# Mixture-of-experts outputs added onto the residual rows in DRAM instead of being gathered by the last pass

## Chip, cores and metric

One core of one Trainium2 chip. The metric is the device time of one execution in microseconds, and lower is better.

## What is computed

One decoder layer for 1024 prompt tokens and 32 sample tokens (T = 1056, D = 1024): a matrix memory and sliding-window attention in parallel, merged onto the residual rows, then a mixture of experts, and a last RMSNorm. In the mixture each token goes to the two best of 8 experts of one of 4 groups, with the gates as weights; every expert is a gated network of width 256. Cut to what the change touches:

```
def expert(args):
    xb, e = args
    return (jax.nn.silu(xb @ w_gate_e[e]) * (xb @ w_up_e[e])) @ w_down_e[e]
...
out = jnp.zeros((n_tok + 1, d), jnp.float32).at[row_tok].add(ys.astype(jnp.float32) * row_w[:, None])
...
x = x + f.reshape(b, t, D_MODEL)
...
y_prompt = _rmsnorm(xp, norm_final)
y_sample = _rmsnorm(xs, norm_final)
```

## The kernel before

Everything is written out by hand for five engines that meet at semaphores: SyncE (`sp`, in the profile SPq) issues most loads and stores, GpSimd (`gp`, POOL) the indirect transfers, ScalarE (`act`) high parts of weights and activations, VectorE (`ve`, DVE) low parts, TensorE (`pe`) products of high and low parts, three for each.

After the merge, the residual rows stand in `x2` and are written to DRAM as `x2_d` (in the profile x_scratch). The normalised rows are in `h2_d` (h_scratch). **Routing** on DVE ranks each token among those of its expert. One matmul with one-hot matrices turns that into `idx`, an integer table of 128 rows by NBLK = 48 blocks, one block for each of 32 experts and 16 for overflow. Part 0 tells which token row a block's partition reads. Part 1 tells where its output goes in `ys_d` (ys_scratch, 2 x 1056 rows). Unused partitions hold an index out of bounds, which a transfer leaves out. `slot` tells each token where its two outputs will be.

**The expert stage** runs over 32 experts, two to a loop iteration (the buffers of the two are called `par` 0 and 1):

- SyncE loads three 1 MB weight blocks an expert into six staging buffers (`next_weights`, L698); each load waits until DVE has split the block that was there (`w_lo`).
- GpSimd gathers the rows of expert e + 4 (`gather`, L2311): copy the index column, wait for it, issue; then it stores the output of expert e (`store_y`, L2323): wait for ScalarE's copy (`e_yc`), copy the index column `dxs` (L2325), wait for it, issue the indirect store (L2328).
- ScalarE copies the output from PSUM to `yo[par]` (`y_out`), which needs the store of two experts before to have landed (`st_y[par]`).
- PE runs gate, transposes, up, and the down product of the expert before.

The first four of the nine residual tiles are loaded into `xr` at the end of this stage (`x_again`, L725), behind the last weights on SyncE. Overflow blocks are skipped when no expert has more than 128 tokens; none has with these inputs.

**The final pass** starts when the last stores have landed (`m_end`). For each of nine tiles of 128 tokens (the last has 32) GpSimd gathers two sets of rows `y1`, `y2` from `ys_d` (L2374), DVE multiplies each with its weight and adds it to `xr` (L2199), ScalarE squares and sums (L1532), DVE makes the mean, GpSimd the reciprocal root (L2380), DVE the normalised rows (L2210), SyncE stores them (L748). Four buffers `xr` take turns, so the load of tile t + 4 waits for the store of tile t.

```
            def store_y(e, par):
                gp.wait_ge(e_yc, E(e))
                gp.tensor_copy(dxs[par][:, :], column(1, e)).then_inc(e_dx, 1)
                gp.wait_ge(e_dx, e + 1)
                gp.sem_inc(carry[2], 1)
                gp.indirect_dma_start(out=ys_d, out_offset=bass.IndirectOffsetOnAxis(ap=dxs[par][:, 0:1], axis=0),
                                      in_=yo[par][:, :], in_offset=None, bounds_check=2 * T - 1,
                                      oob_is_err=False).then_inc(st_y[par], 16)
```

Of the kernel before, what the change touches and what calls it, by code (L numbers as in the profile page):

```python
# [14 lines left out]
F32 = mybir.dt.float32  # L15
# [55 lines left out]
def build(nc, x_prompt, x_sample, state_C, state_n, state_m, cache_k, cache_v, w_in, b_if, norm_mix,  # L71
# [11 lines left out]
    ys_d = nc.dram_tensor("ys_scratch", (2 * T, D), F32, kind="Internal").ap()  # L83
# [17 lines left out]
    with ctx:  # L101
# [124 lines left out]
        with s3:  # L226
            a3 = lambda n, s, dt=F32: alloc(s3, n, s, dt)
            s3b = ExitStack()
            with s3b:
                b3 = lambda n, s, dt=F32: alloc(s3b, n, s, dt)  # L230


                b3("pad3", [128, 2 * NBLK + 4 * NT + 2 * NOVER + 32])
                tng = b3("tng", [128, D])
                tt = [b3(f"tt{i}", [128, D]) for i in range(2 * NX)]
                tin, tmo = tt[0::2], tt[1::2]
                mixT = b3("mixT", [128, KT, T])
                sgt = [b3(f"sgt{i}", [128, T]) for i in range(2)]
                tmp3 = b3("tmp3", [128, NC])

        s4 = ExitStack()
        with s4:
            a4 = lambda n, s, dt=F32: alloc(s4, n, s, dt)
            idx = a4("idx", [128, 2, NBLK], I32)
            slot = a4("slot", [128, 2, NT], I32)
# [3 lines left out]
            with s4a:  # L249
# [7 lines left out]
                emp = b4("emp", [128, 2, NBLK])  # L257
                cmp8 = b4("cmp8", [128, NE, 8])

                b4("rest", [128, 3 * D - 2 * NT * 128 - 2 * NBLK - 8 * NE])  # L260
# [195 lines left out]
        f_y = [sem(f"f_y{i}") for i in range(NX)]  # L456
        f_a = sem("f_a")
# [57 lines left out]
        def LXF(t):  # L515

            return 16 * ((NT - 1 - t % NX) // NX + 1) + 16 * (t // NX + 1)
# [34 lines left out]
        def _(sp):  # L552
# [169 lines left out]
            def x_again(t):  # L722
                if t >= NX:
                    sp.wait_ge(st_f[t % NX], 16 * (t // NX))
                sp.dma_start(xr[t % NX][0:rows(t), :], x2_d[tok(t), :]).then_inc(ld_x[t % NX], 16)  # L725

            for t in range(NX):
                x_again(t)
# [475 lines left out]
        def _(act):  # L1204
# [323 lines left out]
            for t in range(NT):  # L1528
                act.wait_ge(f_a, t + 1)
                if t >= 1:  # L1530
                    act.wait_ge(n_sq, NT + t)
                act.activation(squares[0:rows(t), :], xr[t % NX][0:rows(t), :], ACT.Square,  # L1532
# [4 lines left out]
        def _(ve):  # L1537
# [503 lines left out]
            for k in range(2):  # L2041
# [4 lines left out]
            ov, incl, base, seen = (cnt[:, k, :] for k in range(4))  # L2046
            ve.tensor_reduce(ov, cmp8[:, :, :], AX.X, ALU.add)
            slv = lambda k: sl[:, k, :]
            r_, b_, q_, rr, blk, t0, mq, place = (slv(k) for k in range(8))
# [4 lines left out]
            ve.tensor_tensor_scan(seen, onesf[:, 0:NE], R[:, NT, :], 0.0, ALU.mult, ALU.add)  # L2054
# [3 lines left out]
            ve.tensor_tensor(seen, seen, R[:, NT, :], ALU.subtract)  # L2058
# [22 lines left out]
            ve.tensor_reduce(place, ro, AX.X, ALU.add)  # L2081
# [5 lines left out]
            ve.tensor_tensor(place, place, r_, ALU.add)  # L2087
            ve.drain()
            ve.scalar_tensor_tensor(out=t0.rearrange("p (k t) -> p k t", k=2), in0=place.rearrange(
                "p (k t) -> p k t", k=2), scalar=1.0, in1=bc(C("valid"), [128, 2, NT], 1), op0=ALU.add, op1=ALU.mult)  # L2090
            ve.drain()
            ve.tensor_tensor(OB[:, :, 1, :], OB[:, :, 0, :], bc(t0, [128, 2 * NT, NBLK], 2), ALU.mult)
# [5 lines left out]
            ve.tensor_copy(slot[:, :, :].rearrange("p k t -> p (k t)"), place)  # L2098
# [15 lines left out]
            ve.tensor_scalar(emp[:, :, :], found, 0.0, big[:, 0:1], ALU.is_equal, ALU.mult)  # L2114
            ve.drain()
            ve.scalar_tensor_tensor(out=idx[:, :, :], in0=found, scalar=-1.0, in1=emp[:, :, :],
# [76 lines left out]
            for t in range(NT + 1):  # L2193
                if t < NT:
                    n, x = rows(t), xr[t % NX]
                    ve.wait_ge(ld_x[t % NX], LXF(t))
                    ve.wait_ge(f_y[t % NX], 32 * (t // NX + 1))
                    for k, y in enumerate((y1, y2)):
                        i_ = ve.scalar_tensor_tensor(out=x[0:n, :], in0=y[t % NX][0:n, :],  # L2199
                                                     scalar=wgt[0:n, k, t:t + 1], in1=x[0:n, :],  # L2200
                                                     op0=ALU.mult, op1=ALU.add)
                        if k == 0:
                            ve.drain()
                    i_.then_inc(f_a, 1)
                if t >= 1:
                    u, n, x = t - 1, rows(t - 1), xr[(t - 1) % NX]
# [5 lines left out]
                if t < NT:  # L2212
                    ve.wait_ge(n_sq, NT + t + 1)
                    ve.tensor_scalar(msq[0:rows(t), t:t + 1], ssum[0:rows(t), t:t + 1], 1.0 / D, EPS,
                                     ALU.mult, ALU.add).then_inc(n_ms, 1)
# [3 lines left out]
        def _(gp):  # L2219
# [88 lines left out]
            def column(k, e):  # L2308
                return idx[:, k, e:e + 1] if isinstance(e, int) else idx[:, k, bass.ds(e, 1)]

            def gather(e, par):  # L2311
# [3 lines left out]
                gp.tensor_copy(ixs[par][:, :], column(0, e)  # L2315
# [27 lines left out]
            with gp.Fori(0, NE // 2 - 2) as i:  # L2343
                gather(2 * i + 4, 0)
                store_y(2 * i, 0)
                gather(2 * i + 5, 1)
                store_y(2 * i + 1, 1)
            store_y(NE - 4, 0)
            store_y(NE - 3, 1)
            store_y(NE - 2, 0)  # L2350
            store_y(NE - 1, 1)
            any_ = gp.value_load(ovt[0:1, 0, 0:1], min_val=0, max_val=1)
            with gp.If(any_ > 0):
                with gp.Fori(0, NOVER) as j:
                    used_ = gp.value_load(ovt[0:1, 0, bass.ds(j, 1)], min_val=0, max_val=1)
                    with gp.If(used_ > 0):
                        gather(j + NE, 0)
                        store_y(j + NE, 0)
# [9 lines left out]
            for t in range(NT + 2):  # L2368
                if t < NT:
                    n = rows(t)  # L2370
                    if t >= NX:
# [5 lines left out]
                if t >= 2:  # L2377
                    u, n = t - 2, rows(t - 2)
                    gp.wait_ge(n_ms, NT + u + 1)
                    gp.tensor_tensor(rstd[0:n, u:u + 1], msq[0:n, u:u + 1], mhalf[0:n, 0:1], ALU.pow  # L2380
                                     ).then_inc(n_rs, 1)
# [71 lines left out]
```

## Time and profile before

| | us |
|---|---|
| median of 3 runs (lowest, highest) | 2076.52 (2073.69, 2081.66) |
| the profiled execution | 2079.63 |
| its span | 2077.9 |
| expert stage, first store issued to last | 1715.4 to 2014.7 |
| final pass, last landing to the span's end | 2018.0 to 2077.9 |
| busy: PE, DVE, ACT, POOL | 1835.9, 860.3, 694.8, 338.0 |

Busy times are sums over the span, so they say little of one stage. Tables by stretch, waits and the time from a transfer's issue to its landing are read for the two stages apart. A digit of the page's second part is the busy share of a fortieth of the span, here 52 us.

### The profile page before, as it was taken

The page shows a single profiled execution, that of the slowest core. Times are in us where ns is not written, and L with a number is a line of the kernel's source. Part 1 is how long each engine was busy: PE and PEld are TensorE (multiplying, and loading weights), DVE is VectorE, ACT ScalarE, POOL GpSimd, SP SyncE. Part 2 cuts the span into 40 slices and gives each one's busy share as a digit, 9 for nine tenths or more (in the row PEclk, how much of TensorE's full clock was granted, in tenths as well). Part 3 has the DMA queues.
Part 4 walks back from the last instruction along what each step waited for, and adds up shares of the span by engine and source line. Part 5 has one row for each costly group of instructions (what it writes and reads, how often), then busy time and mean ns, then how long its engine had stood idle before and what let it go on. Part 6 is the DMA issues. An engine that isn't in the chain of part 4 may idle for free.

```text
span 2077.9 us, 33412 instructions
## 1 busy us (share of the span) xinstructions
PE 1835.9 (88%) x12613; PEld 1709.1 (82%) x12614; DVE 860.3 (41%) x1550; ACT 694.8 (33%) x1209; POOL 338.0 (16%) x285
## 2 busy tenths in 40 slices
PE   5999999999999799999999986989999559999960
PEld 4888997997998799889988965989999559999860
DVE  5422222222222001344444445233432569988856
ACT  4322222222221122222323233122202328888841
POOL 3001101101002000000000014000001117765534
PEclk8989999999999899999999986999999869999995
DMA  5033602503405423242222124241422449999967
GB/s 170 1 102 74 116 21 82 109 21 88 104 19 90 98 80 113 79 134 78 80 70 66 51 81 170 92 155 56 154 75 102 167 151 367 376 373 370 362 230 265
DMA packets 150939, 280.26 MB, mean 135 GB/s; under 512 B 44300, under 2 KB 114252, under 8 KB 138524
## 3 DMA queue, kind: packets, MB, share of 16 engines
q1 hardware_dynamic: 112848, 210.67, 30.5%
q0 software_dynamic: 19088, 48.79, 8.1%
q10 hardware_dynamic: 18912, 19.47, 3.2%
q8 instruction: 71, 1.16, 0.2%
q14 instruction: 20, 0.16, 0.0%
HBM read 227.46 MB, written 69.70 MB: 143 GB/s over the span
## 4 chain that ended last, share of the span: by engine, by line
PE 77%; DMA 9%; DVE 5%; issue 4%; ACT 3%; SPq 1%; POOL 1%; DVEq 0%; POOLq 0%; ACTq 0%; PEldq 0%
PE pb L764 17%; PE pb L765 16%; PE pb L766 16%; DMA stg<-in_w_gate_e 6%; PE pw L956 3%; PE pq L976 3%; PE pb L964 2%; PE pw L871 2%; PE pw L764 1%; PE pw L765 1%; PE pw L766 1%; PE pw L860 1%; PE pq L844 1%; PE pq L838 1%; ACT aTh L1212 1%
## 5 line engine op out<-in xcount | busy, mean ns | idle before, releaser
L764 PE MATMUL pb<-aTh,wlo 128*128 128x352 f32 x1152 | 386.0, 335 | 22.5 <-issue 8.9
L764 PE MATMUL pb<-whi,aTl 128*128 128x256 f32 (+1 forms) x1296 | 378.2, 292 | 22.8 <-ACT zo L1212 14.8
L766 PE MATMUL pb<-aTh,whi 128*128 128x352 f32 x1152 | 377.8, 328 | 0.0
L765 PE MATMUL pb<-aTl,whi 128*128 128x352 f32 x1152 | 377.5, 328 | 0.0
L765 PE MATMUL pb<-wlo,aTh 128*128 128x256 f32 (+1 forms) x1296 | 368.2, 284 | 0.0
L766 PE MATMUL pb<-whi,aTh 128*128 128x256 f32 (+1 forms) x1296 | 366.1, 282 | 0.0
L764 PEld LDWEIGHTS pb<-whi,aTl 128*128 128x128 f32 (+1 forms) x1296 | 235.4, 182 | 38.8 <-issue 21.0
L1547 DVE TENSOR_TENSOR wlo<-stage,whi 128x2048 fp32r<-128x2048 f32 x74 | 169.3, 2288 | 230.4 <-ACT whi L1212 229.9
L764 PEld LDWEIGHTS pb<-aTh,wlo 128*128 128x128 f32 x1152 | 223.5, 194 | 27.3 <-issue 20.6
L766 PEld LDWEIGHTS pb<-whi,aTh 128*128 128x128 f32 (+1 forms) x1296 | 236.4, 182 | 1.0
L765 PEld LDWEIGHTS pb<-wlo,aTh 128*128 128x128 f32 (+1 forms) x1296 | 235.2, 181 | 2.1
L765 PEld LDWEIGHTS pb<-aTl,whi 128*128 128x128 f32 x1152 | 223.8, 194 | 0.0
L766 PEld LDWEIGHTS pb<-aTh,whi 128*128 128x128 f32 x1152 | 222.7, 193 | 0.0
L1212 ACT ACTIVATE whi<-stage 128x2048 fp32r<-128x2048 f32 x74 | 141.3, 1911 | 141.8 <-PEq L1075 55.9
L1547 DVE TENSOR_TENSOR aTl<-stg,aTh 128x2048 fp32r<-128x2048 f32 x64 | 146.3, 2289 | 16.9 <-ACT aTh L1212 16.7
L1212 ACT ACTIVATE aTh<-stg 128x2048 fp32r<-128x2048 f32 x64 | 121.9, 1920 | 14.2 <-DMA stg<-in_w_up_e 8.1
L1356 ACT ACTIVATE Pm<-Sm,nmx 128x256 f32<-128x256 f32 x128 | 64.0, 501 | 170.0 <-DVE nmx L1797 170.0
L1212 ACT ACTIVATE zo<-pb 128x256 f32<-128x256 f32 (+1 forms) x90 | 34.5, 383 | 248.6 <-PE pb L766 223.4
L2268 POOL DMA_DIRECT2D o_scratch<-ot x8 | 4.3, 538 | 545.8 <-DVE ot L1818 545.8
L764 PE MATMUL pw<-whi,xl 128*128 128x256 f32 x256 | 74.2, 290 | 2.6 <-DVE xl L2139 2.6
L764 PE MATMUL pw<-aTh,xl 128*128 128x256 f32 x256 | 73.0, 285 | 0.0
L765 PE MATMUL pw<-wlo,xh 128*128 128x256 f32 x256 | 72.6, 284 | 0.0
(369 smaller groups left out, 3077.4 us busy)
## 6 DMA issues: line engine op xcount, KB each, us to landing
stg<-in_w_down_e SPq DMA_DIRECT2D x32, 1024.0 KB, 14.1
stage<-in_w_in SPq DMA_DIRECT2D x30, 1024.0 KB, 5.4
stage<-in_w_gate_e SPq DMA_DIRECT2D x16, 1024.0 KB, 13.5
stage<-in_w_up_e SPq DMA_DIRECT2D x16, 1024.0 KB, 14.3
stg<-in_w_gate_e SPq DMA_DIRECT2D x16, 1024.0 KB, 14.4
stg<-in_w_up_e SPq DMA_DIRECT2D x16, 1024.0 KB, 15.2
zt_scratch<-zo ACTq DMA_DIRECT2D x80, 128.0 KB, 1.7
zg_scratch<-go ACTq DMA_DIRECT2D x48, 176.0 KB, 1.9
```

Source lines behind the costliest of these rows:

```text
L764: pe.matmul(out, ll, rh, start=first, stop=False)
L765: pe.matmul(out, lh, rl, start=False, stop=False)
L766: return pe.matmul(out, lh, rh, start=False, stop=last)
L838: mm = pe.matmul(qc, qT[:, d, tok(c)], Ce[:, d, :], start=(d == 0), stop=(d == 1))
L844: mm = pe.matmul(qc, qTm[:, d, b, :], sC[:, b, d, :], start=(b == 0 and d == 0), stop=(b == NB - 1 and d == 1))
L871: mm = pe.matmul(pw[:, d, 0:MD + 1], kwb[:, b, d * 128:(d + 1) * 128], v1[0:TS, NT - 1, :], start=True, stop=True)
L956: mm = pe.matmul(pw[:, u % 2, c0:c0 + 128], q, kk[lo:lo + AD, gp, :], start=True, stop=True)
L964: mm = pe.transpose(AB[u % 2][:, (2 * e + half) * 128:(2 * e + half + 1) * 128], Pm[u % 2][:, e, half * 128:(half + 1) * 128], ident)
L976: mm = pe.matmul(pq[:, g % 2, jj * 128:(jj + 1) * 128], PTs[u % 2][:, 2 * e + half, :], vv[:, gp * 128:(gp + 1) * 128], start=(half == 0), ...
L1212: return act.activation(out, in_, ACT.Copy, scale=scale)
L1356: i_ = act.activation(Pm[u % 2][:, e, :], Sm[u % 2][:, e, :], ACT.Exp, bias=nmx[:, h:h + 1], accum_out=den[:, h:h + 1])
L1547: ve.tensor_tensor(WL[sl], stg[st][:, :], WH[sl].bitcast(F32), ALU.subtract).then_inc(w_lo, 1)
```

## The change

Each output row is multiplied by its weight when ScalarE takes it out of PSUM, and the store adds it onto the token's row in `x2_d`. The one-hot matmul now yields the weight of each block row (`wsl`) in place of the destination, and the token index serves for both gather and store. As a token's two experts add to the same row, each store waits until the one before has landed. `ys_d`, `slot`, `y1` and `y2` go. The final pass loads nine tiles into nine buffers `xr`, all after `m_end`; the load of the norm's weights `gE` moves to the place where the first four tiles were loaded.

```diff
@@ experts, final pass: buffers
+                gE = c4("gE", [128, D])
...
-                xr = [c4(f"xr{i}", [128, D]) for i in range(NX)]
...
-                gE = d4("gE", [128, D])
-                y1 = [d4(f"y1{i}", [128, D]) for i in range(NX)]
-                y2 = [d4(f"y2{i}", [128, D]) for i in range(NX)]
+                xr = [d4(f"xr{i}", [128, D]) for i in range(NT)]
@@ SyncE
-            for t in range(NX):
-                x_again(t)
+            sp.dma_start(gE[:, :], norm_final.unsqueeze(0).to_broadcast([128, D])).then_inc(ld_n, 16)
...
             sp.wait_ge(m_end, 1)
-            sp.dma_start(gE[:, :], norm_final.unsqueeze(0).to_broadcast([128, D])).then_inc(ld_n, 16)
+            for t in range(NT):
+                sp.dma_start(xr[t][0:rows(t), :], x2_d[tok(t), :]).then_inc(LXF(t)[0], 16)
             for t in range(NT):
                 sp.wait_ge(f_o, t + 1)
                 dst = yp[tok(t), :] if t < NPT else ys_out
-                sp.dma_start(dst, xr[t % NX][0:rows(t), :]).then_inc(st_f[t % NX], 16)
-                if 1 <= t <= NT - NX:
-                    x_again(t + NX - 1)
+                sp.dma_start(dst, xr[t][0:rows(t), :]).then_inc(st_f[t % NX], 16)
@@ ScalarE
                 act.wait_ge(st_y[par], k * 16 + 16)
-                copy(yo[par][:, :].rearrange("p (a n) -> p a n", a=2), pq[:, :, :]).then_inc(e_yc, 1)
+                copy(yo[par][:, :].rearrange("p (a n) -> p a n", a=2), pq[:, :, :],
+                     scale=wsl[:, e:e + 1] if isinstance(e, int) else wsl[:, bass.ds(e, 1)]).then_inc(e_yc, 1)
@@ VectorE, routing
-            ve.tensor_tensor(RO[:, :, :, :], O[:, :, :, :], seen.unsqueeze(1).unsqueeze(1).to_broadcast(
-                [128, 2, NT, NE]), ALU.mult)
...
-            ve.tensor_reduce(place, ro, AX.X, ALU.add)
+            ve.tensor_tensor(wv, wgt[:, :, :], bc(C("valid"), [128, 2, NT], 1), ALU.mult)
...
-            ve.tensor_tensor(OB[:, :, 1, :], OB[:, :, 0, :], bc(t0, [128, 2 * NT, NBLK], 2), ALU.mult)
+            ve.tensor_tensor(OB[:, :, 1, :], OB[:, :, 0, :], bc(wv.rearrange("p k t -> p (k t)"), [128, 2 * NT, NBLK], 2), ALU.mult)
...
+            ve.tensor_copy(wsl[:, :], found[:, 1, :])
@@ VectorE, final pass
-                    n, x = rows(t), xr[t % NX]
-                    ve.wait_ge(ld_x[t % NX], LXF(t))
-                    ve.wait_ge(f_y[t % NX], 32 * (t // NX + 1))
-                    for k, y in enumerate((y1, y2)):
-                        i_ = ve.scalar_tensor_tensor(out=x[0:n, :], in0=y[t % NX][0:n, :],
-                                                     scalar=wgt[0:n, k, t:t + 1], in1=x[0:n, :],
-                                                     op0=ALU.mult, op1=ALU.add)
...
+                    ve.wait_ge(n_sq, NT + t + 1)
+                    ve.tensor_scalar(msq[0:rows(t), t:t + 1], ssum[0:rows(t), t:t + 1], 1.0 / D, EPS,
+                                     ALU.mult, ALU.add).then_inc(n_ms, 1)
@@ GpSimd
-            def store_y(e, par):
+            def store_y(e, par, before):
                 gp.wait_ge(e_yc, E(e))
-                gp.tensor_copy(dxs[par][:, :], column(1, e)).then_inc(e_dx, 1)
+                gp.wait_ge(st_y[1 - par], before)
+                gp.sem_inc(carry[2], 1)
+                gp.tensor_copy(dxs[par][:, :], column(e)).then_inc(e_dx, 1)
                 gp.wait_ge(e_dx, e + 1)
                 gp.sem_inc(carry[2], 1)
-                gp.indirect_dma_start(out=ys_d, out_offset=bass.IndirectOffsetOnAxis(ap=dxs[par][:, 0:1], axis=0),
-                                      in_=yo[par][:, :], in_offset=None, bounds_check=2 * T - 1,
-                                      oob_is_err=False).then_inc(st_y[par], 16)
+                gp.indirect_dma_start(out=x2_d, out_offset=bass.IndirectOffsetOnAxis(ap=dxs[par][:, 0:1], axis=0),
+                                      in_=yo[par][:, :], in_offset=None, bounds_check=T - 1,
+                                      oob_is_err=False, compute_op=ALU.add).then_inc(st_y[par], 16)
...
             gp.sem_inc(m_end, 1)
-            for t in range(NT + 2):
-                if t < NT:
-                    n = rows(t)
-                    if t >= NX:
-                        gp.wait_ge(f_a, t - NX + 1)
-                    for k, y in enumerate((y1, y2)):
-                        gp.indirect_dma_start(out=y[t % NX][0:n, :], out_offset=None, in_=ys_d,
-                                              in_offset=bass.IndirectOffsetOnAxis(ap=slot[0:n, k, t:t + 1], axis=0),
-                                              bounds_check=2 * T - 1).then_inc(f_y[t % NX], 16)
...
+            for u in range(NT):
+                n = rows(u)
+                gp.wait_ge(n_ms, NT + u + 1)
+                gp.tensor_tensor(rstd[0:n, u:u + 1], msq[0:n, u:u + 1], mhalf[0:n, 0:1], ALU.pow).then_inc(n_rs, 1)
```

GpSimd in the second half of a loop iteration of the expert stage, before the change (what an instruction waits for stands in brackets; st_y0 and st_y1 are the landings of stores of even and odd experts):

```order
L2315 COPY ixs<-idx 128x1
L2319 DMA xg<-h_scratch,ixs 128x1024 [waits e_ix]
L2325 ISA [waits e_yc]
L2325 COPY dxs<-idx 128x1
L2326 REGISTER_ALU
L2328 DMA ys_scratch<-yo,dxs 2112x1024 [waits e_dx]
```

The same place with the change:

```order
L2286 COPY ixs<-idx 128x1
L2290 DMA xg<-h_scratch,ixs 128x1024 [waits e_ix]
L2296 REGISTER_ALU [waits e_yc]
L2298 ISA [waits st_y0]
L2298 COPY dxs<-idx 128x1
L2299 REGISTER_ALU
L2301 DMA x_scratch<-yo,dxs 1056x1024 [waits e_dx]
```

The wait for the landing of the store before stands ahead of the copy of the index column, and with it ahead of everything that GpSimd issues later.

SyncE behind the last weights, before the change, and the start of the final pass:

```order
L725 DMA xr<-x_scratch 128x1024 x4
L744 DMA gE<-in_norm_final 128x1024 [waits m_end]
L748 DMA out<-xr 128x1024 [waits f_o] x2
L725 DMA xr<-x_scratch 128x1024 [waits st_f0]
L748 DMA out<-xr 128x1024 [waits f_o]
```

With the change:

```order
L719 DMA gE<-in_norm_final 128x1024
L736 DMA xr<-x_scratch 128x1024 [waits m_end]
L736 DMA xr<-x_scratch 128x1024 x7
L736 DMA xr<-x_scratch 32x1024
L740 DMA out<-xr 128x1024 [waits f_o] x8
L740 DMA out<-xr 32x1024 [waits f_o]
```

All nine loads stand behind `m_end`, and none waits for a store of the final pass.

## Rows read from the trace of the kernel before

**Rows 1.** The page: DMA in 40 slices; chain that ended last by engine
```profile
DMA  5033602503405423242222124241422449999967
...
PE 77%; DMA 9%; DVE 5%; issue 4%; ACT 3%; SPq 1%; POOL 1%; DVEq 0%; POOLq 0%; ACTq 0%; PEldq 0%
```
**Rows 2.** Busy time by stretch: us, each engine, PE clock, DMA share, GB/s
```profile
1750.00:1800.00 50.00, 50.00 (x367) 47.16 (x366) 46.42 (x43) 42.21 (x42) 37.34 (x22) 1.00 1.00 377
...
1850.00:1900.00 50.00, 48.36 (x349) 45.16 (x349) 44.75 (x42) 42.24 (x42) 32.56 (x21) 1.00 0.98 370
...
2000.00:2020.00 20.00, 10.94 (x68) 9.33 (x66) 5.39 (x6) 4.79 (x7) 5.92 (x7) 0.91 0.21 81
2020.00:2078.00 58.00, 0.00 (x0) 0.00 (x0) 35.10 (x36) 10.34 (x18) 26.45 (x26) 0.50 0.73 265
```
**Rows 3.** Chain that ended last, 1905 to 1935: start, us, what
```profile
1912.71 16.42 DMA stg<-in_w_gate_e
...
1931.11 2.37 DVE aTl L1547
```
**Rows 4.** The stores' line: ns min/median/max, first and last start; time to landing
```profile
L2328 POOL DMA_INDIRECT ys_scratch<-yo,dxs x32: 975/2529/2989, 1715.4 to 2014.7; - x32
...
DMA to landing us min/median/max: 3.2/9.5/11.3
```
**Rows 5.** DMA issues from 1700 to 1830: median us to landing
```profile
ys_scratch<-yo,dxs POOLq DMA_INDIRECT x12, 10.8
```
**Rows 6.** DMA from 1830 to 1990: rate; queue, packets, MB, share; issues
```profile
DMA packets 11429, 58.31 MB, mean 364 GB/s; under 512 B 3240, under 2 KB 3240, under 8 KB 5386
...
q0 software_dynamic: 4628, 8.80, 14.3%
...
ys_scratch<-yo,dxs POOLq DMA_INDIRECT x16, 8.7
xg<-h_scratch,ixs POOLq DMA_INDIRECT x15, 8.9
```
**Rows 7.** GpSimd in order of time, 1920 to 1932: start, us, what
```profile
1920.80 1.01 POOL L2328 DMA_INDIRECT ys_scratch<-yo,dxs  x1 [0.88 <-POOL dxs L2325]
...
1928.81 1.45 POOL L2325 COPY dxs<-idx 128x1 int32 x1 [3.24 <-ACT yo L1212]
1931.14 1.01 POOL L2328 DMA_INDIRECT ys_scratch<-yo,dxs  x1 [0.88 <-POOL dxs L2325]
```
**Rows 8.** GpSimd in order of time, the last stores
```profile
1992.33 0.98 POOL L2328 DMA_INDIRECT ys_scratch<-yo,dxs  x1 [0.89 <-POOL dxs L2325]
...
2014.72 0.97 POOL L2328 DMA_INDIRECT ys_scratch<-yo,dxs  x1 [0.86 <-POOL dxs L2325]
```
**Rows 9.** DMA from 2018 to 2078: rate in 40 slices, issues
```profile
GB/s 101 295 270 254 309 273 333 415 197 0 46 145 415 382 289 377 415 418 432 401 421 415 410 382 369 388 407 418 262 371 90 0 131 218 0 300 131 6 0 0
...
gE<-in_norm_final SPq DMA_DIRECT2D x1, 512.0 KB, 3.5
...
out<-xr SPq DMA_DIRECT2D x1, 128.0 KB, 1.9
```
**Rows 10.** All engines in order of time, final pass
```profile
2056.66 2.65 DVE L2199 SCALAR_TENSOR_TENSOR xr<-y,wgt,xr 128x1024 f32<-128x1024 f32 x2 [1.12 <-DMA xr<-x_scratch]
...
2059.22 1.28 DVE L2210 SCALAR_TENSOR_TENSOR xr<-xr,rstd,gE 128x1024 f32<-128x1024 f32 x1
...
2066.19 0.15 DVE L2214 TENSOR_SCALAR msq<-ssum 128x1 f32<-128x1 f32 x1
2066.20 6.33 SPq L748 DMA_DIRECT2D out<-xr  x3
```
**Rows 11.** DVE in order of time, routing
```profile
1659.48 0.76 DVE L2067 TENSOR_TENSOR RO<-O,cnt 128x576 f32<-128x576 f32 x1
...
1661.24 0.75 DVE L2081 TENSOR_REDUCE sl<-RO 128x18 f32<-128x576 f32 x1
```

More of the change, by code:

```diff
@@ L230, in build @@
                 b3 = lambda n, s, dt=F32: alloc(s3b, n, s, dt)
-                b3("pad3", [128, 2 * NBLK + 4 * NT + 2 * NOVER + 32])
+                b3("pad3", [128, 2 * NBLK + 2 * NT + 2 * NOVER + 32])
                 tng = b3("tng", [128, D])
@@ L243, in build @@
             a4 = lambda n, s, dt=F32: alloc(s4, n, s, dt)
-            idx = a4("idx", [128, 2, NBLK], I32)
-            slot = a4("slot", [128, 2, NT], I32)
+            idx = a4("idx", [128, NBLK], I32)
+            wsl = a4("wsl", [128, NBLK])
             wgt = a4("wgt", [128, 2, NT])
@@ L256, in build @@
                 OR = b4("OR", [128, 2 * NT, 128])
-                emp = b4("emp", [128, 2, NBLK])
+                emp = b4("emp", [128, NBLK])
                 cmp8 = b4("cmp8", [128, NE, 8])
-                b4("rest", [128, 3 * D - 2 * NT * 128 - 2 * NBLK - 8 * NE])
+                b4("rest", [128, 3 * D - 2 * NT * 128 - NBLK - 8 * NE])
                 h2T = [b4(f"h2T{i}", [128, KT, 128]) for i in range(2)]
@@ L455, in build @@
         st_y = [sem(f"st_y{i}") for i in range(2)]
-        f_y = [sem(f"f_y{i}") for i in range(NX)]
-        f_a = sem("f_a")
+        ld_y = [sem(f"ld_y{i}") for i in range(NT - NX)]
         f_o = sem("f_o")
@@ L515, in LXF @@
         def LXF(t):
-            return 16 * ((NT - 1 - t % NX) // NX + 1) + 16 * (t // NX + 1)
+            if t < NX:
+                return ld_x[t], 16 * ((NT - 1 - t) // NX + 1) + 16
+            return ld_y[t - NX], 16
         def LX2(t):
@@ L1528, in _ @@
             for t in range(NT):
-                act.wait_ge(f_a, t + 1)
+                act.wait_ge(*LXF(t))
                 if t >= 1:
                     act.wait_ge(n_sq, NT + t)
-                act.activation(squares[0:rows(t), :], xr[t % NX][0:rows(t), :], ACT.Square,
+                act.activation(squares[0:rows(t), :], xr[t][0:rows(t), :], ACT.Square,
                                accum_out=ssum[0:rows(t), t:t + 1]).then_inc(n_sq, 1)
@@ L2045, in _ @@
             ve.drain()
-            ov, incl, base, seen = (cnt[:, k, :] for k in range(4))
+            ov, incl, base = (cnt[:, k, :] for k in range(3))
             ve.tensor_reduce(ov, cmp8[:, :, :], AX.X, ALU.add)
             slv = lambda k: sl[:, k, :]
-            r_, b_, q_, rr, blk, t0, mq, place = (slv(k) for k in range(8))
+            wv = sl[:, 7, :].rearrange("p (k t) -> p k t", k=2)
+            r_, b_, q_, rr, blk, t0, mq = (slv(k) for k in range(7))
             ro = RO[:, :, :, :].rearrange("p k t e -> p (k t) e")
@@ L2085, in _ @@
             ve.drain()
[L2087 to L2091, printed above, removed]
-            ve.tensor_tensor(OB[:, :, 1, :], OB[:, :, 0, :], bc(t0, [128, 2 * NT, NBLK], 2), ALU.mult)
+            ve.tensor_tensor(OB[:, :, 1, :], OB[:, :, 0, :], bc(wv.rearrange("p k t -> p (k t)"), [128, 2 * NT, NBLK], 2), ALU.mult)
             ve.drain()
@@ L2097, in _ @@
             i_.then_inc(r_v, 1)
-            ve.tensor_copy(slot[:, :, :].rearrange("p k t -> p (k t)"), place)
             ve.tensor_scalar(big[:, :], C("tokid")[:, 0:1], float(2 ** 17), None, ALU.add)
@@ L2113, in _ @@
             found = pw[:, 0, 0:2 * NBLK].rearrange("p (k b) -> p k b", k=2)
-            ve.tensor_scalar(emp[:, :, :], found, 0.0, big[:, 0:1], ALU.is_equal, ALU.mult)
+            ve.tensor_scalar(emp[:, :], found[:, 0, :], 0.0, big[:, 0:1], ALU.is_equal, ALU.mult)
+            ve.tensor_copy(wsl[:, :], found[:, 1, :])
             ve.drain()
-            ve.scalar_tensor_tensor(out=idx[:, :, :], in0=found, scalar=-1.0, in1=emp[:, :, :],
+            ve.scalar_tensor_tensor(out=idx[:, :], in0=found[:, 0, :], scalar=-1.0, in1=emp[:, :],
                                     op0=ALU.add, op1=ALU.add)
@@ L2194, in _ @@
                 if t < NT:
-                    n, x = rows(t), xr[t % NX]
-                    ve.wait_ge(ld_x[t % NX], LXF(t))
-                    ve.wait_ge(f_y[t % NX], 32 * (t // NX + 1))
-                    for k, y in enumerate((y1, y2)):
-                        i_ = ve.scalar_tensor_tensor(out=x[0:n, :], in0=y[t % NX][0:n, :],
-                                                     scalar=wgt[0:n, k, t:t + 1], in1=x[0:n, :],
-                                                     op0=ALU.mult, op1=ALU.add)
-                        if k == 0:
-                            ve.drain()
-                    i_.then_inc(f_a, 1)
+                    ve.wait_ge(n_sq, NT + t + 1)
+                    ve.tensor_scalar(msq[0:rows(t), t:t + 1], ssum[0:rows(t), t:t + 1], 1.0 / D, EPS,
+                                     ALU.mult, ALU.add).then_inc(n_ms, 1)
                 if t >= 1:
-                    u, n, x = t - 1, rows(t - 1), xr[(t - 1) % NX]
+                    u, n, x = t - 1, rows(t - 1), xr[t - 1]
                     ve.wait_ge(n_rs, NT + u + 1)
@@ L2211, in _ @@
                                             in1=gE[0:n, :], op0=ALU.mult, op1=ALU.mult).then_inc(f_o, 1)
-                if t < NT:
-                    ve.wait_ge(n_sq, NT + t + 1)
-                    ve.tensor_scalar(msq[0:rows(t), t:t + 1], ssum[0:rows(t), t:t + 1], 1.0 / D, EPS,
-                                     ALU.mult, ALU.add).then_inc(n_ms, 1)
         @block.gpsimd
@@ L2305, in _, with column @@
                     gp.dma_start(h2_d[tok(u), :], h2[u % 2][0:rows(u), :]).then_inc(st_h[u % 2], 16)
-            def column(k, e):
-                return idx[:, k, e:e + 1] if isinstance(e, int) else idx[:, k, bass.ds(e, 1)]
+            def column(e):
+                return idx[:, e:e + 1] if isinstance(e, int) else idx[:, bass.ds(e, 1)]
             def gather(e, par):
                 gp.wait_ge(e_xt, E(e - 2))
-                gp.tensor_copy(ixs[par][:, :], column(0, e)
+                gp.tensor_copy(ixs[par][:, :], column(e)
                                ).then_inc(e_ix, 1)
@@ L2344, in _ @@
                 gather(2 * i + 4, 0)
-                store_y(2 * i, 0)
+                store_y(2 * i, 0, i * 16 + 16)
                 gather(2 * i + 5, 1)
[L2347 to L2351, printed above, removed]
+                store_y(2 * i + 1, 1, i * 16 + 32)
+            store_y(NE - 4, 0, 16 * (NE // 2 - 2) + 16)
+            store_y(NE - 3, 1, 16 * (NE // 2 - 1) + 16)
+            store_y(NE - 2, 0, 16 * (NE // 2 - 1) + 16)
+            store_y(NE - 1, 1, 16 * (NE // 2 - 0) + 16)
             any_ = gp.value_load(ovt[0:1, 0, 0:1], min_val=0, max_val=1)
@@ L2357, in _ @@
                         gather(j + NE, 0)
-                        store_y(j + NE, 0)
+                        store_y(j + NE, 0, 16 * (NE // 2 + 1))
                         gp.wait_ge(st_y[0], j * 16 + 16 * (NE // 2 + 2))
```

13 lines of the change are left out of this document (removed).

## Prediction

> **What bounds the kernel now.** I read the page first: the DMA digits stand at 9 only from slice 34 to slice 38 and in the last two, and the chain of work that ended last gives PE 77% and DMA 9% [rows 1]. So the place of the change has a limit of its own, and the answer has to come from two stretches: the expert stage (1715 to 2015 us) and the final pass (2018 to 2078 us).
>
> The table by stretches comes next [rows 2]. From 1750 to 1800 PE is busy for 50 of 50 us; from 1850 to 1900 it falls to 48.4 and the DMA engines stand at 0.98 with 370 GB/s. In that second part the chain alternates a weight load of 16.42 us with DVE's split of 2.37 us [rows 3]: the wait that ends last is for weights, on full DMA queues. So the stage is bound by PE at first and by transfers later. In the final pass PE does nothing, DMA is 0.73 busy, and the chain passes through gathers, loads and DVE.
>
> What the change touches in the stage is the store of an expert's rows. There are 32, the first issued at 1715.4 and the last at 2014.7, and they take 3.2 to 11.3 us to land, 9.5 as median [rows 4]; 10.8 in the stretch 1700 to 1830, 8.7 after it [rows 5, 6]. Consecutive stores start 10.34 us apart (1920.80 and 1931.14) [rows 7], and from 1715.4 to the 29th store at 1992.33 there are 28 intervals, so 9.89 us each [rows 4, 8]. Today nothing waits for the landing of the store before, and only the reuse of a `yo` buffer waits for the one before that, some 20 us back. **A landing of 8.7 to 10.8 us beside an interval of 9.89 us is the number on which this prediction turns.**
>
> **The change part by part.** The profiled execution took 2079.6 us, 3.1 above the median of 2076.5; the sum is made against it and 3.1 taken off at the end.
>
> *The store's new wait.* A store must now see the one before land. From there to its own issue GpSimd still copies the index column (1.45 us beside a busy DVE), waits 0.88 us for its semaphore [rows 7] and needs some 0.1 us to take up the landing: I take 2.3. With today's landing of 8.7 us the interval is already 11.0, with 10.8 it is 13.1, both over 9.89. Queued behind the waiting store on GpSimd is the gather two experts ahead. Its landing takes 8.9 us [rows 6], and its rows are wanted almost two intervals later, so it has room. ScalarE waits next: `y_out` fills the other `yo` buffer and then blocks until the store in flight lands, and its weight splits stand behind that. What ScalarE, DVE and PE owe for one more expert is at most the 9.89 us of today, so they follow the stores and do not add to them.
>
> *The addition in the store.* No row shows an accumulating transfer. It writes the same rows, and reads them from DRAM first. Lower end: nothing, it lands like the plain store. Upper end: a gather and a store one after the other, 8.9 + 8.7 = 17.6 us. Between these I take the extra bytes at the rate of this queue. Queue 0 moves 8.80 MB in 14.3% of 16 engines for 160 us [rows 6], which is 0.17 us of one engine for a 4 KB row; an expert has 2112 / 32 = 66 rows. Over 16 engines their second reading costs 0.7 us, through half of the engines 1.4. The stage moves 364 GB/s at full queues, while the final pass, whose rows fill all 128 partitions, reaches 432 [rows 6, 9]; that speaks for engines loaded unevenly, since the 66 rows sit in the low partitions. I take 1.1 us.
>
> *The interval.* 8.7 + 1.1 + 2.3 = 12.1. At this pace the queues are no longer always full (9.89 + 1.1 us of transfers in 12.1), and an almost idle queue lands a store in 3.2 us [rows 4], so I take 0.3 off: **11.8 us**. 28 x (11.8 - 9.89) = +53.5 us. The last three stores took 22.4 us (1992.33 to 2014.72 [rows 8]). With lighter queues, landings that grow by 1.1 and the turn, they take about 25.8: +3.4. The last landing grows by 1.1. Stage: **+58.0 us**.
>
> *A rule against this sum.* The profile says that a store lands in 3.2 us on idle queues and 8.7 to 10.8 us in the stage [rows 4 to 6]. The Trainium skill (DMA: Bandwidth & Descriptors, Anatomy of one DMA) gives a fixed 2.0 us plus the bytes at 436 GB/s for a DMA from GpSimd, which would be 2.6 us here as an estimate. By that rule the new wait hides and the stage adds nothing; the measured row decides, and the low figure fits only the last store.
>
> *The final pass.* It lasts from 2018.0, the last landing, to 2077.9: 59.9 us. The 18 gathers, the two DVE products of each tile (2.65 us for two [rows 10]) and the waits of loads on stores all go. New are nine loads of x2 after the last landing; four of them used to run under the end of the experts, where queues are light, so they are now paid. Work: 4.33 MB in, 4.33 MB out. The first tile lands 3.5 us after issue, as `gE` does [rows 9], and the other 8.13 MB at about 410 GB/s of that view take 19.8. From the last store's landing to the span's end it is 3.5 us (issued by 2072.5 [rows 10], landed after 1.9 [rows 9], end 2077.9). With 0.7 for the issue between these, the pass takes 27.5. DVE needs 1.28 + 0.15 us a tile [rows 10], nine times, so it stays inside that. **-32.4 us**. The load of `gE` moves under the experts: nothing.
>
> *Routing.* DVE loses a product and a reduction over 576 elements (0.76 and 0.75 us [rows 11], 0.1 of it overlapped) and five small instructions, and gains two small ones, on the path to the first gather: -1.9. The eviction of `yo` by ScalarE becomes a copy with a scale from a column, at the same 1.03 us; it is 0 in the sum because its engine is not full (42 of 50 us [rows 2]), and would be 0.1 to 0.2 us an expert for the address without that cover.
>
> **Sum:** 2079.6 + 58.0 - 32.4 - 1.9 = 2103.3, so **2100 us** for the median, 1.1% slower.
>
> **The rivals.**
>
> *Transfers decide, the landing shortens.* A slower interval thins the queues more than I allow. Then only the added bytes count: 9.89 + 0.7 = 10.6 us, +20 us in the stage, 2063 to 2070 in the end; with uneven engines up to 2080. For it: landings depend strongly on load [rows 4]. Against: at 10.6 us the queues are still full, and at full queues the landing alone is 8.7.
>
> *The store's wait hides altogether, and the kernel is faster.* The mechanism: landings fall to 7.3 us or below as soon as GpSimd has one store in flight, so the POOL wait for `st_y` ends before `yo` is ready. The point from which it decides is 9.89 - 2.3 = 7.6 us less the addition. The stage keeps its pace, the pass loses 32.4, the routing 1.9, the last landing adds 1.1: 2043. For it speaks the 3.2 us of the last store, against it every store before 1990 [rows 4 to 6]. It is also what the rule of the Trainium skill named above would give.
>
> *The addition costs far more than its bytes.* If a row's reading, adding and writing follow each other, landings grow by 3 us instead of 1.1 and GpSimd's issue stays at the 3 us of the first stretch: 13.5 us an interval, +101 in the stage, 2146.
>
> *The final pass keeps much of its length.* Loads that all start after the last landing, and stores on the same queue, could hold it at 44 us instead of 27.5: 2117. For it: both need the same engines; against: the pass reaches 432 GB/s already.
>
> **How the numbers follow.** Forecast (interval 11.2 to 12.8, which is 2083 to 2128): 0.45. Transfers decide: 0.22. Wait hidden: 0.07. Costly addition: 0.20. Long final pass: 0.06. About 0.5%, 10 us, is what a measurement of this kernel can tell from no change: 2066 to 2087. Faster takes the hidden wait and 0.13 of the second case, 0.20. The same takes 0.09 of that and 0.10 of the forecast's low end, 0.19. Slower is the rest, 0.61. The range leaves out the hidden wait with a little of its neighbour, and the far end of the costly addition: 2060 to 2160.
>
> **What would show it.** Right: GpSimd's wait before the copy of `dxs` ends on the landing of the store before, no longer on ScalarE's `yo`; stores 11.8 us apart; PE with gaps and the DMA share below 0.98 in the stage; a final pass of some 28 us at 400 GB/s or more. Wrong: a wait before `dxs` that still ends on `yo`; an interval below 10.6; landings of 13 us or more; loads of weights that still end the chain.

## The result and the profile after

The changed kernel takes 2106.34 us (median of 4 runs, 2099.61 to 2115.01), the kernel before beside it 2079.09 us. The ratio is 1.0129 with a 95% interval of 1.0075 to 1.0184: **slower by 1.3%**. The forecast was 2100 us, slower. The profiled execution took 2099.6 us with a span of 2097.9, 20.0 us longer than the span before.

GpSimd's wait has moved, as this part of its order of time shows (start, length, idle time before and what ended it), beside [rows 7]:

```profile
1915.73 0.18 POOL L2298 COPY dxs<-idx 128x1 int32 x1 [5.27 <-DMA x_scratch<-yo,dxs]
1916.89 1.60 POOL L2301 DMA_INDIRECT x_scratch<-yo,dxs  x1 [0.98 <-POOL dxs L2298]
...
1926.44 1.84 POOL L2298 COPY dxs<-idx 128x1 int32 x1 [4.59 <-DMA x_scratch<-yo,dxs]
1929.16 1.60 POOL L2301 DMA_INDIRECT x_scratch<-yo,dxs  x1 [0.88 <-POOL dxs L2298]
```

The copy of `dxs` used to be released by ScalarE's `yo`; now the landing of the store before releases it. The waits from 1730 to 2020 us (who waited for whom: us in total, times, longest) carry this to the other engines:

```profile
POOL dxs L2298 <- DMA x_scratch<-yo,dxs: 116.7, 24, 6.2
ACT yo L1202 <- DMA x_scratch<-yo,dxs: 45.6, 17, 4.4
PEld pb L1122 <- DMA xg<-h_scratch,ixs: 43.2, 18, 4.3
```

The chain that ended last runs from store to store in the stage; in the kernel before it ran through PE at first and through weight loads later [rows 3]. Three of its five landings from 1880 to 1930:

```profile
1891.37 11.69 DMA x_scratch<-yo,dxs
1905.22 10.28 DMA x_scratch<-yo,dxs
1916.89 9.32 DMA x_scratch<-yo,dxs
```

The table by stretches (columns as in [rows 2]) has PE at 45 of 50 us and the DMA engines at 0.89 in one stretch of the stage, and 333 GB/s as the mean of the final pass. TensorE's granted clock is 0.94 in that stretch, where it was 1.00; PE has gaps there and isn't on the chain from 1880 to 1930.

```profile
1850.00:1900.00 50.00, 45.19 (x308) 42.51 (x308) 38.56 (x38) 36.06 (x36) 25.76 (x17) 0.94 0.89 300
2072.00:2098.00 26.00, 0.00 (x0) 0.00 (x0) 11.98 (x18) 10.34 (x18) 9.75 (x9) 0.50 0.85 333
```

The store's line (ns min/median/max, first and last start; us to landing) answers to [rows 4]:

```profile
L2301 POOL DMA_INDIRECT x_scratch<-yo,dxs x32: 1566/1602/3495, 1712.6 to 2066.6; - x32
...
DMA to landing us min/median/max: 6.0/9.7/12.0
```

The 29th store and the start of the last pass, in the order of time:

```profile
2043.48 3.06 POOL L2301 DMA_INDIRECT x_scratch<-yo,dxs  x1 [0.88 <-POOL dxs L2298]
...
2072.63 5.29 SPq L736 DMA_DIRECT2D xr<-x_scratch  x9
```

So the difference of the two spans adds up, each from two starts in the same line:

| part | before | after | forecast | measured |
|---|---|---|---|---|
| routing, to the first store | 1715.4 | 1712.6 | -1.9 | -2.8 |
| 28 intervals between stores | 28 x 9.89 | 28 x 11.82 | +53.5 | +54.0 |
| last three intervals | 22.4 | 23.1 | +3.4 | +0.7 |
| last landing | 3.2 | 6.0 | +1.1 | +2.8 |
| final pass | 59.9 | 25.3 | -32.4 | -34.6 |
| sum | | | +23.7 | +20.1 |

### The profile page after: what moved, and what is told of

It reads as the page before. It is cut to its first block, busy times and chain, and to the rows that moved or that the text cites. A ratio compares the mean times of both kernels' runs of the same rounds, so it can differ in the third digit from the quotient of the medians.

```text
span 2097.9 us, 33423 instructions
## 1 busy us (share of the span) xinstructions
PE 1849.4 (88%) x12613; PEld 1720.8 (82%) x12614; DVE 837.4 (40%) x1527; ACT 693.4 (33%) x1209; POOL 294.2 (14%) x267
## 4 chain that ended last, share of the span: by engine, by line
PE 71%; DMA 16%; issue 4%; DVE 4%; ACT 2%; POOL 1%; SPq 1%; DVEq 0%; POOLq 0%; ACTq 0%; PEldq 0%
PE pb L754 17%; PE pb L755 16%; PE pb L756 16%; DMA x_scratch<-yo,dxs 14%; PE pw L946 3%; PE pq L966 3%; PE pb L954 2%; PE pw L861 2%; PE pw L850 1%; PE pq L834 1%; PE pq L828 1%; DMA zt_scratch<-zo 1%; POOL dxs L2298 1%; PE pq L841 1%; PE pq L1097 1%
## 5 line engine op out<-in xcount | busy, mean ns | idle before, releaser
L754 PEld LDWEIGHTS pb<-aTh,wlo 128*128 128x128 f32 x1152 | 223.8, 194 | 27.5 <-issue 20.9
L1122 PE MATMUL pb<-cst,xg 128*128 128x128 f32 x256 | 39.6, 303 | 52.7 <-DMA xg<-h_scratch,ixs 39.8
L1122 PEld LDWEIGHTS pb<-cst,xg 128*128 128x128 f32 x256 | 33.8, 198 | 56.2 <-DMA xg<-h_scratch,ixs 43.2
```

The source lines that it names most:

```text
L754: pe.matmul(out, ll, rh, start=first, stop=False)
L1122: mm = pe.transpose(TB[0][k // 4][:, (k % 4) * 128:(k % 4 + 1) * 128], xg[par][:, k:D:KT], ident)
```

## The experiments

The interval of 11.82 us can have two causes: **the wait** (a landing and a turn of GpSimd are longer than an expert), or **the bytes** (the addition reads each row again, and the DMA engines were already full). The first four runs take away one, the other, both, and a piece of the wait. "Interval" below is always the distance of the 29th store's start from the first one's, over 28, in the one execution of each kernel that was profiled. Executions of one kernel lie up to some 20 us apart (e9: 2071 to 2089 us), so an interval difference of 0.3 us or less needs the medians beside it.

**e1, no wait between stores, addition kept.**

```diff
-                gp.wait_ge(st_y[1 - par], before)
...
-                gp.indirect_dma_start(out=x2_d, out_offset=bass.IndirectOffsetOnAxis(ap=dxs[par][:, 0:1], axis=0),
+                gp.indirect_dma_start(out=(x2_d, x3_d)[par], out_offset=bass.IndirectOffsetOnAxis(ap=dxs[par][:, 0:1], axis=0),
```

> The changed kernel, but experts of odd number add onto a second tensor in DRAM (written beside the first one before the experts begin), so no store has to wait for the one before. The final pass still reads the first tensor alone: the contributions of odd experts are left out of the output. Theory 'wait' (the interval of 11.8 us between stores is the landing of one store, 9.7 us, plus 2.1 us until the next): the interval falls to 9.9 to 10.6 us, and the time by 34 to 53 us, to some 2055 to 2072 us. Theory 'bytes' (the second reading of the rows fills the DMA engines, the wait costs nothing of its own): the interval stays at 11.8 us and the time at 2106 us.

Measured: 2076.07 us, ratio to the kernel before 0.9973 [0.9947, 0.9999]. The interval is (2017.89 - 1712.96) / 28 = 10.89 us. That is neither forecast: the wait costs 0.9 us an interval, and 1.0 us more than before remains without it. What remains is transfers. DMA issues and queues of this run from 1730 to 2000, and a piece of its chain from 1880 to 1930:

```profile
DMA packets 17833, 90.72 MB, mean 336 GB/s; under 512 B 5073, under 2 KB 5073, under 8 KB 8450
...
q0 software_dynamic: 7272, 13.85, 20.1%
...
stage<-in_w_up_e SPq DMA_DIRECT2D x13, 1024.0 KB, 18.1
...
x_scratch<-yo,dxs POOLq DMA_INDIRECT x25, 10.5
```

```profile
1897.69 17.78 DMA stage<-in_w_gate_e
```

Weights land after 18.1 us, and the chain of this run goes through weight loads again. The 336 GB/s are not to be set beside the 364 of the kernel before [rows 6] as they are: 25 stores and 25 gathers of 66 rows are 13.5 MB, and queue 0 counts 13.85, so an added row is counted once, like a plain one. The second reading shows only in time. From 1730 to 1980 us the packets' own records give 159 ns for each row of 4 KB in e3 (plain stores), and here 159 ns for some and 327 ns for the others. Counted once more, the added rows would bring the rate to some 361 GB/s, an estimate (6.8 MB in 270 us).

**e2, the wait kept, plain stores.**

```diff
-                                      oob_is_err=False, compute_op=ALU.add).then_inc(st_y[par], 16)
+                                      oob_is_err=False).then_inc(st_y[par], 16)
```

> The changed kernel with its wait for the landing, but the store writes its rows plainly and doesn't add: the residual and one of each token's two outputs are left out of the result. Theory 'wait': the landing goes back to 8.7 to 9.0 us, the interval to 11.0 to 11.3 us, and the time falls by 14 to 22 us, to 2084 to 2092 us. Theory 'bytes': without the second reading the interval is that of the kernel before, 9.9 us, and the time some 2050 us.

Measured: 2068.21 us, ratio 0.9938 [0.9915, 0.9962]; interval (2018.60 - 1718.32) / 28 = 10.72. Against the 9.89 us of the kernel before, the wait alone lengthens the interval by 0.83 us. The landings take 8.6 us as median; the "wait" theory had the direction, but its lower end was 0.3 us and 16 us of time too high. The last of the 28 intervals is only 5.6 us here; the 27 before it have a mean of 10.9. GpSimd still waits for landings, by the waits of this run from 1730 to 2000:

```profile
POOL dxs L2298 <- DMA x_scratch<-yo,dxs: 81.3, 25, 5.3
```

**e3, neither.** The edits of e1 and e2 together.

> Neither the wait nor the addition: plain stores, odd experts to a second tensor, the final pass reads the first one alone, so the sums of residual and outputs are left out. Both theories expect the stage of the kernel before, 9.9 us an interval. What is left of the change is the short final pass (34.6 us less) and the shorter routing (2.8 us less), with some 2 us for the writing of the second tensor: 2044 us. If the time stays above 2060 us, the stage has a third cost that neither names.

Measured: 2043.72 us, ratio 0.9837 [0.9782, 0.9892]; interval 9.89. As expected, there is no third cost in the stage: the short final pass and the shorter routing, less the writing of the second tensor, are worth 38 us together.

**e4, the index column copied ahead of the wait.** Full output.

```diff
-                gp.wait_ge(st_y[1 - par], before)
                 gp.sem_inc(carry[2], 1)
                 gp.tensor_copy(dxs[par][:, :], column(e)).then_inc(e_dx, 1)
                 gp.wait_ge(e_dx, e + 1)
+                gp.sem_inc(carry[2], 1)
+                gp.wait_ge(st_y[1 - par], before)
                 gp.sem_inc(carry[2], 1)
```

> The changed kernel, full output; GpSimd copies the column of indices ahead of the wait for the landing, so only the issue is left behind it. Theory 'wait': the time from a landing to the next store's issue falls from 2.1 us to about 0.6 us, the interval from 11.8 to 10.3 to 10.6 us, the time by 34 to 42 us, to 2064 to 2072 us, which is below the kernel before. Theory 'bytes': nothing moves, 2106 us.

Measured: 2094.71 us, ratio 1.0062 [1.003, 1.0094]; interval 11.54. **A miss for both**: the copy and its wait are gone from the turn (the time from a landing to the next store), as these rows of GpSimd show, but only 0.28 us of the interval with them, and 12 us of the median time.

```profile
1906.09 1.99 POOL L2302 DMA_INDIRECT x_scratch<-yo,dxs  x1 [5.69 <-DMA x_scratch<-yo,dxs]
...
1909.16 2.40 POOL L2290 DMA_INDIRECT xg<-h_scratch,ixs  x1 [0.88 <-POOL ixs L2286]
1911.57 0.20 POOL L2297 COPY dxs<-idx 128x1 int32 x1
1918.02 1.60 POOL L2302 DMA_INDIRECT x_scratch<-yo,dxs  x1 [6.25 <-DMA x_scratch<-yo,dxs]
```

From 1730 to 2000 the stores of this run land after 10.6 us and the gathers after 11.2 us:

```profile
x_scratch<-yo,dxs POOLq DMA_INDIRECT x24, 10.6
xg<-h_scratch,ixs POOLq DMA_INDIRECT x23, 11.2
```

A gather is issued some 3 us after a store and lands 11.2 us later, so after the next store has been issued into the same queue. The landing is no constant to be added to a turn. Along the chain from store to store the turn falls from 1.8 us in the change to 0.9 here, as means, so longer landings took back some 0.6 of 0.9 us; how much of that is the gather ahead in the queue and how much the fuller queues, no run separates.

**Uneven DMA engines.** e1 left 1.0 us for bytes that should cost less: the second reading of 66 rows is 0.27 MB, 0.7 us at the stage's own rate, and the queues ran at some 361 GB/s with it where the final pass reaches 432 [rows 9]. The Trainium skill (DMA: Bandwidth & Descriptors, The descriptor swizzle) says that of a transfer to 128 partitions the lower 64 are served by eight of the 16 engines. An expert's 66 tokens fill the partitions from 0 up, which would put nearly all rows of gather and store on half of the engines. The next five runs deal the tokens out: partition p of a block holds the token of rank `iop[p]` instead of rank p, and nothing else changes. The first 64 tokens then stand in partitions 0 to 31 and 64 to 95, half of them in the lower 64 partitions and half in the upper.

```diff
+            for h in range(2):
+                for j in range(2):
+                    ve.tensor_copy(iop[:, 64 * h + 32 * j:64 * h + 32 * j + 32].rearrange("p (a b) -> p a b", a=8),
+                                   io[:, 64 * j:64 * j + 64].rearrange("p (b c a) -> p c a b", b=4, c=2)[:, h])
...
-            ve.tensor_tensor(OR[:, :, :], bc(io, [128, 2 * NT, 128], 1), bc(rr, [128, 2 * NT, 128], 2), ALU.is_equal)
+            ve.tensor_tensor(OR[:, :, :], bc(iop[:, :], [128, 2 * NT, 128], 1), bc(rr, [128, 2 * NT, 128], 2), ALU.is_equal)
```

The packets' records of the runs bear this out, though no row names an engine. From 1730 to 1980 us, of the time in which any 4 KB row of GpSimd's queue is in transfer, more than eight are in transfer at once for 0.3% in the kernel before and 2.3% in e1, and with spread rows for 7.9% (e7) and 26% (e8).

**e5, the change with spread rows.**

> The changed kernel, full output; the tokens of an expert no longer fill partitions 0, 1, 2 and so on of its block, but are dealt out over all 128 partitions (64 tokens as four rows to each group of eight partitions that one DMA engine serves, in place of eight rows on half of the engines). Theory 'uneven': the rows of gather and store load half of the DMA engines, and these set both the landing of a store and the rate of the weights. Then the landing falls from 9.7 to 7.0 to 8.0 us, the interval from 11.8 to 9.7 to 10.3 us, the time by 42 to 58 us, to 2048 to 2064 us, below the kernel before. Theory 'latency': the landing is mostly the wait of a small transfer behind full queues, however its rows lie; interval 11.4 to 11.8 us, time 2095 to 2106 us.

Measured: 2076.50 us, ratio 0.9974 [0.9951, 0.9997]; interval 11.29. Some 30 us less than the change (22.5 between the two profiled spans, as the profiled execution of the change is its fastest), though only 0.53 us an interval, between the two theories. The rest of the gain lies outside the 28 intervals: the last landing is 4.4 us instead of 6.0, and the last three intervals take 19.0 us instead of 23.1. The chain is no longer one of stores alone; 4.5% of it from 1730 to 1990 are landings of gathers.

**e6, spread rows and early copy.** The edits of e5 and e4.

> The spread rows and the index column copied ahead of the wait, full output. Early copy alone gave 0.3 us an interval, as the landing grew in return. Theory 'uneven': with lighter engines TensorE's own 9.6 us an interval is reached, 9.6 to 9.9 us, time 2040 to 2052 us. Theory 'latency': 11.1 to 11.5 us, 2085 to 2095 us.

Measured: 2063.05 us, ratio 0.9911 [0.9886, 0.9936]; interval 10.64. The early copy takes 0.65 us from the interval here and 0.28 with dense rows, but the profiled execution is the fastest of nine; by the medians it is worth 13.5 us here and 11.6 with dense rows, so no clear difference. Neither range was met; stores still wait for stores.

**e7, the kernel before with spread rows.**

> The kernel before, full output, with the rows of its blocks dealt out over all partitions. Theory 'uneven': the second part of its expert stage is no longer held by loaded engines; the interval falls from 9.89 to 9.6 us, the weights land sooner than the 14 to 16 us of that part, time 8 us less than before. The final pass is untouched. Theory 'latency': no change.

Measured: 2071.72 us, ratio 0.9952 [0.9931, 0.9973]; interval (1987.18 - 1718.39) / 28 = 9.60. As "uneven" had it. The last landing falls from 3.2 to 2.6 us. Where PE had 48.36 of 50 us at 370 GB/s [rows 2], it now has all 50 at 387:

```profile
1850.00:1900.00 50.00, 50.00 (x370) 47.30 (x369) 46.26 (x41) 42.94 (x42) 37.26 (x22) 1.00 1.00 387
```

**e8, no wait, addition, spread rows.**

> Two sums without a wait between stores (the contributions of odd experts are left out of the output) and spread rows. The first of them alone had an interval of 10.9 us and the weight loads landed after 18 us, that is, transfers decide. Theory 'uneven': the added reading then costs 0.2 us at most and the interval is 9.6 to 9.9 us, time 2035 to 2048 us. Theory 'latency': 10.7 to 10.9 us, 2070 to 2076 us.

Measured: 2037.97 us, ratio 0.9798 [0.9758, 0.9838]; interval 9.60. PE is busy for 50 of 50 us from 1850 to 1900, so TensorE sets the pace again: spread over all engines, what the addition costs is hidden under it. Its stores take 11.0 us to land as median, longer than in the change, and nobody waits for that.

**e11, wait, plain stores, spread rows.**

> The wait kept, plain stores (the sums are left out of the output), spread rows: with the others this closes the table of wait, addition and spreading. If the wait costs what a landing behind full queues costs, the interval stays clearly over 9.6 us: landing 7.8 to 8.4 us and 2.1 us more, 10.0 to 10.5 us, time 2040 to 2055 us. If the uneven engines were the cause of the long landings, the interval is 9.6 to 9.8 us and the time 2030 to 2036 us.

Measured: 2039.08 us, ratio 0.9751 [0.9723, 0.978]; interval (1991.85 - 1709.48) / 28 = 10.08; landing 7.2 us as median, shorter than either theory named, and the time 1 us under the range of the first. The wait still costs 0.5 us an interval, so it is not only the uneven engines that lengthen landings.

The table of all three factors, interval in us (e3, e2, e1 and the change; e7, e11, e8 and e5; e7 is the kernel before, since the change without both was not run with spread rows):

| | neither | wait | addition | both |
|---|---|---|---|---|
| dense rows | 9.89 | 10.72 | 10.89 | 11.82 |
| spread rows | 9.60 | 10.08 | 9.60 | 11.29 |

With dense rows the two costs add up (0.83 + 1.00, and 1.93 together; over the first 27 intervals 1.05 + 1.00, and 2.03). With spread rows they don't (0.48 + 0.00, and 1.69 together): without the wait both kernels stand at TensorE's 9.60 us, and a longer landing costs only who waits for it.

**e9, the wait made needless, full output.** A token's two experts lie in the same group of eight. If even steps take experts 0 to 15 and odd steps 16 to 31, neighbouring stores never touch the same row, and stores of the same parity already follow each other through `yo`. Cut to its core (the overflow's table of experts is mapped back likewise):

```diff
+            ve.tensor_scalar(ehi[:, :, :], ee[:, :, :], 16.0, 31.0, ALU.is_ge, ALU.mult)
+            ve.drain()
+            ve.scalar_tensor_tensor(out=ee[:, :, :], in0=ee[:, :, :], scalar=2.0, in1=ehi[:, :, :],
+                                    op0=ALU.mult, op1=ALU.subtract)
...
+                if half is not None:
+                    w, e = w.rearrange("(h i) p k n -> h i p k n", h=2)[par], half
...
-                gp.wait_ge(st_y[1 - par], before)
+                if before is not None:
+                    gp.wait_ge(st_y[1 - par], before)
...
-                store_y(2 * i, 0, i * 16 + 16)
+                store_y(2 * i, 0)
```

> Full output, one sum. Experts run in the order 0, 16, 1, 17 and so on. A token's two experts lie in one group of eight, so stores of odd and even steps never touch the same row; stores of one step parity already follow each other through the reuse of their yo buffer. So the wait for the store before goes, without a second tensor. With two sums and no wait the interval was 10.9 us, held by the weights' transfers; the same is expected here: interval 10.7 to 10.9 us, time 2068 to 2078 us (routing has two small steps more, the writing of a second tensor is gone). If the wait mattered only through the second tensor's writes or the left out sums, it would be 11.8 us and 2106 us.

Measured: 2078.24 us, ratio 0.9974 [0.9952, 0.9997]; interval 10.87. The interval of e1, with one sum and the whole output. The median lies 0.2 us above the range.

**e10, e9 with spread rows, full output.**

> The same with the rows of each block dealt out over all partitions; full output. Neither the wait nor the uneven engines are left, so TensorE's own pace is expected, 9.6 us an interval, a final pass of 25 us as in the change, time 2030 to 2042 us, 1.8 to 2.4% below the kernel before and 3 to 3.6% below the change. If something of the addition remains, for example the longer landing at the end or TensorE waiting for gathers, 2050 us or more.

Measured: **2038.08 us**, ratio 0.9756 [0.9719, 0.9794], 2.4% below the kernel before; interval (1981.45 - 1712.72) / 28 = 9.60. PE is full in the stage, by the table by stretches:

```profile
1850.00:1900.00 50.00, 50.00 (x363) 47.03 (x362) 46.48 (x43) 42.82 (x42) 36.84 (x23) 1.00 1.03 390
```

And GpSimd waits for ScalarE again, by the waits from 1730 to 2000 us:

```profile
POOL dxs L2326 <- ACT yo L1210: 31.9, 29, 5.2
```

## Why the prediction was right, and where it was not

**The place.** "A landing of 8.7 to 10.8 us beside an interval of 9.89 us" held: GpSimd's wait ends on a landing, ScalarE's `y_out` waits next, the final pass shrinks to less than half. Every sign of being right in the last part of the prediction came out as named, with one exception below. The forecast of 2100 us is 6 us under the median; over the kernel before it is 23.5 us, and 27 were measured.

**The interval.** 11.8 was forecast and 11.82 measured. The mechanism is the one of the sum, landing and turn one after the other, and the plain store bears out its parts: without the addition the sum gives 8.7 - 0.3 + 2.3 = 10.7, and e2 measured 10.72; the addition's 1.1 is the 1.10 between e2 and the change. Behind the exact hit stand two errors that cancel, which is luck: along the chain the landings have a mean of 10.1 us, not 9.5, and the turn 1.8 us, not 2.3. Two things the sum didn't have. The addition costs 1.00 us even where nobody waits, on the weights' transfers, so taking the wait away brings the interval back to 10.89 and not to 9.89; the rival "transfers decide" was true one floor lower. And the landing depends on when it is asked for: read as parts that could be taken away singly, the sum would give e4 1.2 to 1.5 us, and it won 0.28. Why the landing grows by just that much stays open.

**The price of the addition.** No row of before showed it. On light queues the last store's landing went from 3.2 to 6.0 us: 2.8 us where I took 1.1 (1.8 with spread rows, 2.6 to 4.4). The median landing of all stores was 9.7 us against the 9.5 that the 1.1 and the relief of 0.3 make of 8.7. So the upper rival, landings 3 us longer and 13.5 us an interval, was wrong in the stage, where the rate argument was near; for the last landing its 3 us was the nearer figure.

**Uneven engines.** Raised as a choice between 0.7 and 1.4 us and half taken. e7 and e8 bear it out: even the kernel before gains 0.5%, and the addition's cost goes from 1.00 us an interval to none that shows under TensorE's pace.

**The gathers.** "It has room" was wrong. A gather is issued behind the waiting store and lands 10 us later, and TensorE's operand loads (PEld) waited 43.2 us for gathers from 1730 to 2020. In the change this costs nothing of its own, since the chain runs from store to store.

**The final pass.** 25.3 us against 27.5: one transfer stream, 8.65 MB at 333 GB/s over the 26 us of the table. This is the exception, since 400 or more was named; the mean takes in an idle start and a thin end, and from 2076 to 2094 us it is 382. The rival with 44 us was wrong. The rule of the Trainium skill (DMA: Bandwidth & Descriptors, Anatomy of one DMA), 2.0 us and the bytes at 436 GB/s, would have given 2.6 us for a store and with it the rival's kernel of 2043 us, 1.7% under the one before. It agrees with none of the median landings, 7.2 us and more in every run. It agrees with the shortest ones of plain stores with spread rows, the last of e7 and e11: 2.6 us, when the weights have landed.

**Routing and the last stores.** -2.8 instead of -1.9, and +0.7 instead of +3.4; the last three intervals fall to 8.6, 7.4 and 7.0 us as the queues empty, 23.1 us together where I took 25.8. ScalarE's copy to `yo` took 1.12 us instead of the same 1.03, off the chain.

## What to carry to other kernels

A store that others must wait for is priced by its time to landing in the stretch where it runs, not by its bytes: compare the landing row with the interval of the loop before adding such a wait. When two loop steps conflict on memory, look first for an order of steps in which neighbours cannot conflict; here that was worth some 28 us, and the wait goes without a second buffer. When DMA engines are full at a rate below what other stretches reach, look at which partitions carry the rows; dealing them out was a table of 128 numbers, and took the time with the new order from 2078 to 2038 us.

## What was not expected of the hardware

- An accumulating indirect store of some 66 rows of 4 KB lands 2.8 us later than a plain one on light queues (6.0 and 3.2 us), and 1.8 us later when its rows lie spread (4.4 and 2.6). Its packets take 327 ns where plain ones take 159, and the byte counts of the profile don't show the difference.
- Landings grow when they are asked for sooner: taking 0.9 us out of the turn behind a landing lengthened the median landing from 9.9 to 10.6 us from 1730 to 2000.
- Rows packed into the low partitions cost the kernel before 0.29 us an expert (9.89 and 9.60), on weight loads that have nothing to do with those rows: 370 GB/s with dense rows and 387 with spread ones, from 1850 to 1900.
